# Half of the closing norm's scale held in PSUM and multiplied on VectorE

### Which function is being tuned?

```python
def _ln_plain(x):
    xf = x.astype(jnp.float32)
    mu = jnp.mean(xf, -1, keepdims=True)
    var = jnp.mean(jnp.square(xf - mu), -1, keepdims=True)
    return (xf - mu) * lax.rsqrt(var + LN_EPS)

def _ln_affine(x, g, b):
    return _ln_plain(x) * g + b

    f_out, conv_new = _conv_ffn(h2, conv_buf, lw['w_up'], lw['w_gate'], lw['conv_w'], lw['conv_b'], lw['w_down'])
    x2 = _ln_affine(DN_ALPHA * x1 + gt_f * f_out, lw['ln2_g'], lw['ln2_b'])
```

### Which lines change?

The upper half (columns 512 to 1023) of the scale vector is copied by ScalarE into PSUM bank 7 once the decode sums have been read from there. For every tile, VectorE multiplies the upper half of the normalized tile by that PSUM copy; it does so between the next tile's aggregation of statistics and its wait for ScalarE's square root. GpSimd multiplies only the lower half, waits for VectorE's half, and adds the shift over the whole width. For the last prompt tile GpSimd now does the lower half of both operations, and VectorE the upper half of both. SyncE waits for both engines before the last store.

```diff
--- before.py
+++ after.py
@@ -2351,7 +2351,8 @@
     stored = [sem("fd_stored0"), sem("fd_stored1")]
     x_in, actd_done, dec_done, w_scaled, gate_in, dec_read = (
         sem("fd_" + x) for x in ("x_in", "actd_done", "dec_done", "w_scaled", "gate_in", "dec_read"))
-    dve_scaled = sem("fd_dve_scaled")
+    high_scaled, high_shifted, g2_copied = sem("fd_high_scaled"), sem("fd_high_shifted"), sem("fd_g2_copied")
+    LO, HI = slice(0, 512), slice(512, D)
     (c_in, c_mm, c_read, dve, mm_done, up_read, conv_done, gelu_done, gate_read, act_hi, act_lo, hi_done, lo_done, new_read, new_stored,
      acc_read, g2_in, b2_in, stat_done, std_done, rec_done, norm_done, scaled, pool_own, last_read) = (
         sem("fu_" + x) for x in ("c_in", "c_mm", "c_read", "dve", "mm_done", "up_read", "conv_done", "gelu_done", "gate_read",
@@ -2472,10 +2473,9 @@
             sp.wait_ge(last_read, 1)
             sp.dma_start(o["ffn_conv_p"][0, 0].rearrange("j (f p) -> (j f) p", p=P), lastR[:, :]).then_inc(new_stored, 16)
             for n, t in enumerate(tiles):
+                sp.wait_ge(scaled, n + 1)
                 if t == NT - 1:
-                    sp.wait_ge(dve_scaled, 1)
-                else:
-                    sp.wait_ge(scaled, n + 1)
+                    sp.wait_ge(high_shifted, 1)
                 dst = o["y_p"][0, P * t:P * t + P, :] if t < NT else o["y_s"][:, 0, :]
                 if n >= 2:
                     sp.wait_ge(stored[n % 2], 16 * (n // 2))
@@ -2622,6 +2622,9 @@
                     down_done(act, group_of[f - AR])
                 act.activation(r(acth[:, f % AR, :]), cv[:, :], ACT.Copy).then_inc(act_hi, 1)
                 high("down", f)
+            act.wait_ge(dec_read, 4)
+            act.wait_ge(g2_in, 16)
+            act.activation(PS[:, BANKS, :], g2[:, HI], ACT.Copy).then_inc(g2_copied, 1)
             for n, t in enumerate(tiles):
                 q, b = rows[t], n % 2
                 act.wait_ge(stat_done, n + 1)
@@ -2665,7 +2668,7 @@
                 low("down", f)
             pool.wait_ge(g2_in, 16)
             pool.wait_ge(b2_in, 16)
-            for n, t in enumerate(tiles[:-1]):
+            for n, t in enumerate(tiles):
                 q = rows[t]
                 if n:
                     pool.wait_ge(scaled, n)
@@ -2673,9 +2676,13 @@
                     pool.wait_ge(lo_done, len(units))
                     pool.wait_ge(act_lo, FT)
                 pool.wait_ge(norm_done, n + 1)
-                pool.tensor_tensor(y[q, t, :], y[q, t, :], g2[q, :], ALU.mult).then_inc(pool_own, 1)
+                pool.tensor_tensor(y[q, t, LO], y[q, t, LO], g2[q, LO], ALU.mult).then_inc(pool_own, 1)
                 pool.wait_ge(pool_own, n + 1)
-                pool.tensor_tensor(y[q, t, :], y[q, t, :], b2[q, :], ALU.add).then_inc(scaled, 1)
+                if t < NT - 1 or t == NT:
+                    pool.wait_ge(high_scaled, n + 1)
+                    pool.tensor_tensor(y[q, t, :], y[q, t, :], b2[q, :], ALU.add).then_inc(scaled, 1)
+                else:
+                    pool.tensor_tensor(y[q, t, LO], y[q, t, LO], b2[q, LO], ALU.add).then_inc(scaled, 1)
 
         @block.vector
         def _(v):
@@ -2753,6 +2760,11 @@
                 v.bn_stats(st6[rows[t], n % 2, half, :], y[rows[t], t, 512 * half:512 * half + 512]).then_inc(dve, 1)
                 own.n += 1
 
+            def scale_high(n, t):
+                q = rows[t]
+                v.wait_ge(norm_done, n + 1)
+                v.tensor_tensor(y[q, t, HI], y[q, t, HI], PS[q, BANKS, :], ALU.mult).then_inc(high_scaled, 1)
+
             def normalize(n, t):
                 q, b = rows[t], n % 2
                 mv_, sd_, nb_ = mv[q, b], sd[q, b:b + 1], nb[q, b:b + 1]
@@ -2760,6 +2772,8 @@
                 if n >= 2:
                     v.wait_ge(norm_done, n - 1)
                 v.bn_aggr(mv_, st6[q, b]).then_inc(stat_done, 1)
+                if n:
+                    scale_high(n - 1, tiles[n - 1])
                 v.wait_ge(std_done, n + 1)
                 own.then(v.reciprocal(sd_, sd_))
                 v.tensor_scalar(nb_, mv_[:, 0:1], sd_, -1.0, ALU.mult, ALU.mult).then_inc(rec_done, 1)
@@ -2776,6 +2790,7 @@
             own.then(v.scalar_tensor_tensor(ydec, ydec, ALPHA, drow, ALU.mult, ALU.add))
             for half in range(2):
                 statistics(0, NT, half)
+            v.wait_ge(g2_copied, 1)
             normalize(0, NT)
             for n, t in enumerate(tiles):
                 if t == NT:
@@ -2786,12 +2801,10 @@
                     v.wait_ge(acc_read, 2 * NT * (NG - 1) + 2 * t + half + 1)
                     statistics(n, t, half)
                 normalize(n, t)
-            t = NT - 1
-            v.wait_ge(g2_in, 16)
+            scale_high(NT, NT - 1)
+            v.wait_ge(high_scaled, NT + 1)
             v.wait_ge(b2_in, 16)
-            v.wait_ge(norm_done, NT + 1)
-            own.then(v.tensor_tensor(y[:, t, :], y[:, t, :], g2, ALU.mult))
-            v.tensor_tensor(y[:, t, :], y[:, t, :], b2, ALU.add).then_inc(dve_scaled, 1)
+            v.tensor_tensor(y[:, NT - 1, HI], y[:, NT - 1, HI], b2[:, HI], ALU.add).then_inc(high_shifted, 1)
 
 
 # ---- launch: one core; inputs as the reference has them, and arrays that depend on shapes alone ----
```

### Where does the old version spend its time?

One profiled execution on the slowest core, in us unless ns is written; L12 is line 12 of the kernel. 1 busy time (PEld: TensorE's weight loads), 2 busy tenths in 40 slices (PEclk: granted clock), 3 DMA queues, 4 the chain that ended last, 5 costly groups with the idle time before them and its releaser, 6 DMA issues. The chain is left out here.

```text
span 2704.7 us, 33949 instructions
## 1 busy us (share of the span) xinstructions
PE 2374.1 (88%) x14212; PEld 1928.4 (71%) x14212; DVE 926.3 (34%) x1759; ACT 632.4 (23%) x1288; POOL 650.3 (24%) x397
## 2 busy tenths in 40 slices
PE   3996999995799988994766998998799999999996
PEld 2983454553466668994646998843798998998995
DVE  6011120113166661119932004344242332332326
ACT  2111121111056551223412212012221211211212
POOL 3201000010011112203413211035333423423436
PEclk8997999997799998997867999999799999999998
DMA  6524342323400004100033102221321201201102
GB/s 229 165 102 189 117 149 77 109 90 110 177 27 27 2 2 132 44 13 8 3 127 119 47 24 63 85 72 47 121 62 33 71 24 47 71 24 48 57 30 80
DMA packets 133395, 204.48 MB, mean 76 GB/s; under 512 B 14982, under 2 KB 101056, under 8 KB 128258
## 3 DMA queue, kind: packets, MB, share of 16 engines
q1 hardware_dynamic: 124923, 150.80, 17.4%
q0 software_dynamic: 8320, 51.51, 5.2%
HBM read 180.21 MB, written 26.36 MB: 76 GB/s over the span
## 5 line engine op out<-in xcount | busy, mean ns | idle before, releaser
L2525 PE MATMUL PS<-part_hi,w_ff_hi 128*128 128x344 f32 x1056 | 339.7, 322 | 0.0
L2525 PE MATMUL PS<-part_lo,w_ff_hi 128*128 128x344 f32 x1056 | 337.9, 320 | 0.0
L2525 PE MATMUL PS<-part_hi,w_ff_lo 128*128 128x344 f32 x1056 | 337.8, 320 | 0.0
L791 PE MATMUL PS<-XT,w 128*128 128x508 f32 (+1 forms) x640 | 237.0, 529 | 0.0
L2525 PEld LDWEIGHTS PS<-part_hi,w_ff_hi 128*128 128x128 f32 x1056 | 199.5, 189 | 6.2 <-issue 5.8
L2525 PEld LDWEIGHTS PS<-part_hi,w_ff_lo 128*128 128x128 f32 x1056 | 199.2, 189 | 0.0
L2525 PEld LDWEIGHTS PS<-part_lo,w_ff_hi 128*128 128x128 f32 x1056 | 198.9, 188 | 0.3
L791 PEld LDWEIGHTS PS<-XT,w 128*128 128x128 f32 x640 | 110.8, 190 | 120.9 <-issue 120.8
L2644 POOL TENSOR_TENSOR w_ff_lo<-w_raw,w_ff_hi 128x1024 fp32r<-128x1024 f32 x44 | 105.6, 2400 | 301.0 <-ACT w_ff_hi L2598 301.0
L1434 ACT ACTIVATE scores<-scores,mins_p 128x640 f32<-128x640 f32 (+5 forms) x192 | 112.9, 590 | 166.4 <-DVE mins_p L1478 166.4
L2697 DVE TENSOR_SCALAR conv_sb<-up_sb,conv_wT 128x1024 f32<-128x1024 f32 x22 | 41.9, 1905 | 293.5 <-ACT up_dec L2614 293.5
(11 more groups left out here) (480 smaller groups left out, 4858.7 us busy)
## 6 DMA issues: line engine op xcount, KB each, us to landing
w_ada_late<-w_ada SPq DMA_DIRECT2D x8, 2048.0 KB, 10.8
w_raw<-w_up SPq DMA_DIRECT2D x22, 512.0 KB, 5.2
w_raw<-w_gate SPq DMA_DIRECT2D x22, 512.0 KB, 4.3
w_raw<-w_down SPq DMA_DIRECT2D x22, 512.0 KB, 3.8
w_ada_sb<-w_ada SPq DMA_DIRECT2D x4, 2048.0 KB, 17.6
w_hg_raw<-w_in SPq DMA_DIRECT2D x16, 512.0 KB, 3.7
w_merge_raw<-w_in SPq DMA_DIRECT2D x16, 512.0 KB, 3.8
h_hi_rows<-h_hi SPq DMA_DIRECT2D x1, 4128.0 KB, 15.0
```

The lines of the kernel that those rows point to most:

```text
L791: last = pe.matmul(PS[:, 4 + hh, 0:2 * nb * wide(u)], w1[:, 8 * r + j, P * hh:P * hh + P], XT[:, u % 2, j, 0:2 * nb, r:r + wide(u)], start ...
L2525: last = pe.matmul(PS[:, e % BANKS, 0:cols], r(wt[:, s, k, :]), r(ht[:, k, t0:t0 + cols]), start=k + i == 0, stop=k == KD - 1 and i == 2)
```

### What were the times without the change?

| what | value |
|---|---|
| time, median of 3 runs | 2707.81 us (2707.09 to 2710.89) |
| the profiled execution's own time | 2706.53 us |
| its span | 2704.7 us |
| granted TensorE clock, mean of the span | 0.936 |
| busy: TensorE / VectorE / ScalarE / GpSimd | 88% / 34% / 23% / 24% |

### What did the forecast say?

GpSimd was taken as the bound at the end: seven rounds of 3.85 us bring its eighth add to 2690.8, the last tile to 2694.0, the store to 2697.8, 6.9 us sooner. Predicted 2700.9 us, range 2698.0 to 2704.5.

### What happened to the run time?

The edit hardly moved the run time (-0.30%).

| | before | changed |
|---|---|---|
| median of 11 runs each | 2707.74 us (2703.34 to 2711.37) | 2699.46 us (2696.67 to 2704.93) |
| ratio to before | | 0.9970, 95% interval 0.9961 to 0.9980 |
| profiled execution: span | 2704.7 us | 2697.4 us |
| VectorE's first aggregation of the norm starts at | 2657.00 | 2657.53 |
| the stretch from there to the span's end | 47.70 us | 39.87 us |

The kernel is faster by 8.3 us in the medians and by 7.3 us in the two profiled spans. Everything ahead of the norm came 0.53 us later in the second profile, so the norm itself gained 7.83 us. I call the time from that first aggregation to the end of the span "the stretch". Whole executions of one kernel scatter by several microseconds, mostly ahead of the norm as far as the traces tell: in all six traces of this case GpSimd's first operation of the norm starts 2.39 us after that aggregation.

What follows compares the result with a forecast made beforehand.

Steps and rivals of the forecast that it cites:

- GpSimd bounds the closing norm: At the end GpSimd runs multiply and add back to back for eight tiles, some 4.95 us a tile; VectorE's round takes 3.40.
- VectorE has room for it: In the norm's rounds, VectorE's added 0.69 us multiply fills its 0.36 us wait; its round of 3.75 us nearly matches GpSimd's.
- its new multiply does not contend with GpSimd: VectorE's multiply from PSUM runs beside GpSimd, as the accumulation from PSUM did at 0.69 us with GpSimd at 2.41.
- GpSimd's round: One tile's multiply and add on GpSimd: from some 4.95 us to 1.3 + 2.4 + 0.15 = 3.85 us.
- the strongest case against itself: VectorE's new multiply collides with GpSimd: eight rounds grow by 0.8 us each, the tail by about 3 us, giving 2710.5 us.
- the price of the end: In the collision case, the growth of the tail after the eight rounds: about 3 us.
- VectorE's round: VectorE's work per tile in the norm: 3.40 us grows to 3.75 us with a 0.69 us multiply, 0.36 filling its wait.
- The first add's wait: GpSimd's first add in the norm must wait for VectorE until about 2661.4 and ends near 2663.9.
- The last tile on GpSimd: Lower half of the last tile: two operations of 1.3 us, 0.2 of gaps, 0.4 us lost to VectorE's shift.
- The tail: After GpSimd's last operation, the store behind it takes 3.5 to 4.4 us to the span's end.
- GpSimd's end: GpSimd's eighth add ends at 2690.8 and its lower half of the last tile at 2694.0.
- the forecast end of the span: After the last store the profiled span ends near 2697.8, 6.9 us sooner.

### Why was the prediction right, and which of its terms were off?

The prediction was 2700.9 us in a range of 2698.0 to 2704.5; 2699.46 was measured, from 2707.74. The gain was 8.3 us where 6.9 was forecast. The interval of the ratio (0.9961 to 0.9980) leaves a gain of 5 to 11 us, so the times alone do not check single terms; the traces do. The prediction said that GpSimd bounds the closing norm, that its rounds shrink because half of the multiply goes to VectorE, and that VectorE has room for it because its new multiply does not contend with GpSimd. These steps held.

**The main cause.** The gain is the halved GpSimd multiply in eight tiles. Its first eight multiplies took 19.9 us before and 10.3 us after, and GpSimd's round fell from 4.97 to 3.85 us (predicted: 4.95 and 3.85). With only these eight tiles divided and the last one left as before, the kernel took 2699.16 us, ratio 0.9969 (0.9960 to 0.9979), and the stretch from the norm's first aggregation to the end fell from 47.70 to 39.05 us. With only the last tile divided it took 2706.59 us, ratio 1.0003 (0.9990 to 1.0016), and the stretch stayed at 47.74. So the division of the last tile gives nothing; in the full change the stretch is 39.87. Left whole on VectorE, the last tile was done 35.73 us after the first aggregation; in the full change GpSimd works on it until 36.77 us.

**Why VectorE could take it.** The scale's upper half lies in PSUM. With the same division of work but that operand read from SBUF, the kernel took 2704.96 us and the stretch was 44.38 us. VectorE's multiply of a 128-row tile then lasted 1.4 to 1.6 us instead of 0.63 to 0.69, as it stood still until GpSimd's running operation ended; GpSimd's next add waited 0.69 us for it, and the round grew from 3.85 to 4.48 us. The prediction had this as the strongest case against itself, a collision of the new multiply with GpSimd, and gave it a wrong price: 0.8 us in each of eight rounds and 3 us at the end. (These terms add up to 9.4 us; the 2710.5 us that it wrote for this case lie 9.6 above its forecast.) Provoked, the collision cost 4.5 us: 0.60 us a round over seven rounds, and 0.33 us at the end, where GpSimd's last operation took 1.59 us instead of 1.26. So the price of the end was furthest off. GpSimd's multiplies in the rounds kept their 1.3 us; only the 0.55 us of VectorE's own work, and the handing over, came between them and the adds. And with the collision the kernel was not slower than before (ratio 0.9993, 0.9983 to 1.0002), as this case would have had it.

The Trainium skill, in "SBUF — State Buffer", section "SBUF: two separate sides", says that a VectorE operation with two SBUF inputs and a GpSimd operation that reads SBUF share a port pair under an exclusive lock: whichever starts first has it for the whole instruction. The traces agree in every such pair that was looked at. In the kernel before, five operations around its last tile show it. Three of them are these; the other two are VectorE's multiply of 3.29 us at 2686.72 and GpSimd's multiply of 3.20 us at 2689.01:

```profile
2690.04 3.25 DVE L2794 TENSOR_TENSOR y_sum<-y_sum,w_raw 128x1024 f32<-128x1024 f32 x1
...
2686.59 2.34 POOL L2678 TENSOR_TENSOR y_sum<-y_sum,w_raw 128x1024 f32<-128x1024 f32 x1
...
2692.29 3.20 POOL L2678 TENSOR_TENSOR y_sum<-y_sum,w_raw 128x1024 f32<-128x1024 f32 x1
```

VectorE's full-width multiply was issued at 2686.72 and ended at 2690.01, that is 1.08 us after GpSimd's add ended at 2688.93, though that add still took its 2.34 us; GpSimd's next operation, issued at 2689.01, ended at 2692.21, 2.20 us after VectorE's. The next two repeat it: VectorE's ended at 2693.29, 1.08 us after GpSimd's, and GpSimd's at 2695.49, 2.20 us after VectorE's. Durations of 3.29 and 3.20 us are thus a wait and an ordinary operation, not two slowed ones. The prediction set both beside the 2.34 us that GpSimd takes alone and read them as a slow-down of both; what GpSimd lost in a round of the provoked case was VectorE's 0.55 us and the handing over.

**VectorE's round: mis-sized, without effect.** The prediction added 0.69 us for the multiply to VectorE's round of 3.40 us, took off the 0.36 us wait that it fills, and arrived at 3.75 us (the terms give 3.73), nearly even with GpSimd's 3.85. The round was 3.51 us. Two terms of that sum were off. The multiply costs 0.55 us, not 0.69, from its start at 2672.09 to the reciprocal at 2672.64, as it follows the aggregation without a gap and the next instruction begins before its recorded end. The wait that it replaces was longer than its label: from the aggregation's start to the reciprocal's the kernel before took 2674.69 - 2674.12 = 0.57 us, the changed one 2672.64 - 2671.97 = 0.67, so only 0.1 us was added. The kernel before:

```profile
2674.12 0.21 DVE L2762 BATCH_NORM_AGGREGATE mv<-stats 128x2 f32<-128x12 f32 x1
2674.69 0.16 DVE L2764 RECIPROCAL sd<-sd 128x1 f32<-128x1 f32 x1 [0.36 <-ACT sd L2628]
```

With the multiply done twice the round became 4.10 us, GpSimd waited 0.31 us in it, and the stretch grew by 2.7 us; with the prediction's sizes the round would have been 3.75 + 0.69 = 4.44 us and the stretch 4.9 us longer. As GpSimd sets the pace, this error did not reach the forecast time.

**The first add's wait.** GpSimd's first add had to wait for VectorE's first multiply, predicted for 2661.4 us; it began at 2662.10, of which 0.53 us is the later start of the norm. That wait costs GpSimd 0.8 us once, and later rounds have none. The changed kernel:

```profile
2661.27 0.69 DVE L2766 TENSOR_TENSOR y_sum<-y_sum,PS 8x512 f32<-8x512 f32 x1
...
2662.10 2.40 POOL L2683 TENSOR_TENSOR y_sum<-y_sum,w_raw 8x1024 f32<-8x1024 f32 x1 [0.89 <-DVE y_sum L2766]
```

**The last tile on GpSimd.** Predicted were two operations of 1.3 us, 0.2 of gaps and 0.4 lost to VectorE's shift, 3.2 us after the add of the tile before. It took 2694.30 - 2691.30 = 3.00 us, with 1.59 us for the multiply, 0.3 more than alone.

**The tail: the term that was mis-sized.** Predicted were 3.5 to 4.4 us from GpSimd's last operation to the end of the span, with 3.8 in the sum; it was 3.10, against 4.38 before. Before, SyncE issued the last two stores together, at 2700.35 and 2700.83, and both had to go out in that time:

```profile
2700.35 0.81 SPq L2482 DMA_DIRECT2D out_y_p<-y_sum  x2
```

In the changed kernel the last is issued 3.0 us after the one before it, and goes alone:

```profile
2694.33 0.33 SPq L2482 DMA_DIRECT2D out_y_p<-y_sum  x1
```

With only the last tile divided the tail was 3.11 us as well. GpSimd's end was forecast for 2694.0 and came at 2694.30, of which 0.53 us is the later start of the norm. So the forecast end of the span, 2697.8, and the 2697.4 of the profile lie so near each other partly by chance: in the norm itself 7.83 us were gained and not 6.9, 0.7 of the difference in the tail and 0.2 in the last tile. The late start, which the prediction does not have, hid most of that.

**The sum.** GpSimd's multiplies take 9.61 us less (0.86 of it a collision with VectorE's full-width pair that is gone), its adds 0.77 less (the other such collision), the last tile 3.00 more, the first wait 0.82 more: 6.55 us, to rounding. The tail gives 1.28 us. Together they are the 7.83 us of the stretch. The two collisions (1.7 us) and the tail (1.3 us) that the kernel before had around its last tile are gone, and the same 3.0 us are spent again on GpSimd's new work on it. What remains is the gain of the halved multiplies in the first eight tiles, less the first wait.

### What carries over to other kernels?

When one engine sets the pace, price the work moved off it on that engine and check only that the receiving engine's round stays below it; the receiver's slack is best read as start to start of its neighbouring instructions, not as its labelled wait. Before giving VectorE an elementwise operation beside a busy GpSimd, ask how many of its inputs lie in SBUF: with the repeated operand in a free PSUM bank the two ran side by side here; with both in SBUF more than half of the gain was lost (4.5 of 7.8 us). And divide the last piece only if it shortens what ends last: leaving it whole on the engine that was idle cost nothing here, and the stretch ended 0.8 us earlier (39.05 us against 39.87).

### What did the runs show of the hardware that was not expected?

- Between VectorE with two SBUF inputs and GpSimd these traces show no sharing, but turns of a whole instruction, in the order in which they were issued: in the kernel before, GpSimd's multiply issued at 2689.01 came after VectorE's of 2686.72. In the run that reads the scale from SBUF, VectorE's 512 columns ended 0.55 us after GpSimd's operation; in the kernel before, 1,024 columns ended 1.08 us after it. The recorded duration contains the wait, and no idle time is shown ahead of it.
- A long record can be a wait that costs nothing itself. In the changed kernel VectorE's last shift is recorded with 2.74 us, as it was issued 0.14 us after GpSimd's add of 2.34 us; it ended 0.54 us after that add, and nothing on the way to the end waited for its result. What it did cost is 0.33 us on GpSimd, whose next multiply, issued while the shift was under way, took 1.59 us instead of 1.26.
- VectorE's multiply with one input in PSUM kept 0.63 to 0.69 us beside a busy GpSimd in all eight 128-row tiles, and in these rounds GpSimd's multiplies kept 1.27 to 1.30 us and its adds 2.34 to 2.42. The kernel before had shown this only for the accumulation.
